# Four 512-column products into PSUM per chunk that nothing reads, in the RWKV state loop of a two-layer encoder

## The chip, the cores and the metric

The kernel runs on one core of a Trainium2 chip. The metric is the device time of one execution in microseconds. The kernel before takes 1540.09 us, the median of 3 runs (1538.73 to 1541.79).

## The reference, cut to what matters

The program computes two pre-norm residual layers on an input of 1024 tokens by 1024 features in fp32. The first layer holds a gated delta rule and windowed attention. The second holds an S5 state space model and RWKV-7 time mixing. The change touches the RWKV-7 state alone, in the second layer: 8 heads of width 64, each with a state S of 64 by 64 that is carried over the tokens.

```python
def step(S, inp):
    r_t, w_t, k_t, v_t, a_t, b_t = inp
    sa = jnp.einsum('bhvk,bhk->bhv', S, a_t)
    S = S * w_t[:, :, None, :] + sa[..., None] * b_t[:, :, None, :] + v_t[..., None] * k_t[:, :, None, :]
    return S, jnp.einsum('bhvk,bhk->bhv', S, r_t)

xs = tuple(jnp.moveaxis(t, 1, 0) for t in (rh, wh, kh, vh, a_vec, b_vec))
_, y = lax.scan(step, jnp.zeros((bsz, H, Dh, Dh), F32), xs)
```

The kernel does not step by token. It takes 8 chunks (NT) of 128 tokens. Inside a chunk the recurrence is a triangular system, whose inverse is prepared ahead; the state is carried from chunk to chunk.

## The kernel before

The 8 heads are split into two halves of 4 heads. One call of `r7_state` handles one half, so it runs twice. Each call stands in a block of programs that share the engines (`side_by_side`): every program is a generator for each engine that yields a due number, and `in_turn` writes out the instructions of all programs of an engine in the order of these numbers. What an engine does in which order is thus fixed when the kernel is built; engines meet through semaphores only.

The first state block holds `r7_state` of the first half and `invert` of the second half's triangular blocks, whose products are those of line 831 and whose vector work sits on DVE and ACT (line 808 among them). The second state block holds `r7_state` of the second half and `r7_finish` of the first (its transposes are line 2563, its long DVE passes lines 2541 and 2545).

What PE does for chunk c, in order, with the line numbers of the profile:

- `from_tokens` (L2382) and the product with the state (L2400) into bank 3, which DVE copies to R (L2450).
- for the next chunk, `turn(c + 1, 0)`: three transposes into bank 2 (L2366), which ACT copies out (L2469), and `pairs(c + 1, 0)`: products of 64 rows (L2376) into banks 6 and 7, which DVE takes with a predicated copy (L2440).
- the solve: 4 products of the inverted blocks with R into bank 4 (L2410). ACT copies the solved rows to SA with the sign changed (L2482).
- `turn(c + 1, 1)`, the first output products (L2419), `pairs(c + 1, 1)`.
- PE waits for SA (`sa_out`) and then makes the state's increase (L2425, L2426), the rest of the outputs (L2382 and L2431). DVE adds to S and scales it (L2459, L2462), ACT copies the outputs (L2488).

The two places that the change touches are these:

```python
def turn(c, j):
    if c or j:
        pe.wait_ge(tok_out, 2 * c + j)
    for i, src in enumerate((x.b, x.k, x.v)):
```

```python
yield 10 * c + 6
pe.wait_ge(sa_out, c + 1)
for j in range(2):
    nc.tensor.matmul(solve[:, j, :], tok[j][c % 2][:, 1, :], tok[j][c % 2][:, 2, :], start=True, stop=False)
```

`co.hot_r` is a rounded fp32 (fp32r) tile of 128 by 32 with a single one in each row; it stays in SBUF for the whole program. The kernel before has products whose weights are one of its columns, spread to 128 (L1041, L1042, L686, L687).

Of the kernel before, what the change touches and what calls it, by code (L numbers as in the profile page):

```python
# [19 lines left out]
D, T, P = 1024, 1024, 128  # L20
# [138 lines left out]
def bc(ap, n):  # L159

    p, a = ap.shape
    return ap.rearrange("p (a o) -> p a o", o=1).to_broadcast([p, a, n])
# [2174 lines left out]
def r7_state(co, x):  # L2337

    nc = co.nc
    half = x.half
    mask = co.at(A_CST + C_M4, (3, P)).bitcast(I32)
    ident = co.at(A_CST + C_ID, (P,))
    tok = [[co.at(A_T + 384 * (2 * j + i), (3, P)) for i in range(2)] for j in range(2)]
    S, R, SA = (co.at(A_T + 1536 + 256 * i, (2, P)) for i in range(3))
    zeroed, turned, tok_out, pairs_made, kept, rs, r_out, solved, sa_out, ys, y_out, grown, added, updated = (  # L2350
        co.sem(f"r7s{half}_{y}") for y in ("zeroed", "turned", "tok_out", "pairs_made", "kept", "rs", "r_out", "solved", "sa_out", "ys", "y_out", "grown", "added", "updated"))
    both = lambda b: co.ps[:, b, 0:2 * P].rearrange("p (j t) -> p j t", j=2)
    turns, read, solve, out = co.ps[:, 2, 0:3 * P], both(3), both(4), both(5)
    scores = lambda h: co.ps[:, 6 + h % 2, 0:3 * P]
    halves = [slice(0, 64), slice(64, 128)]

    def gpsimd(pool):
        yield -1
        nc.gpsimd.memset(S, 0.0).then_inc(zeroed, 1)

    def tensor(pe):
        def turn(c, j):
            if c or j:
                pe.wait_ge(tok_out, 2 * c + j)
            for i, src in enumerate((x.b, x.k, x.v)):
                last = nc.tensor.transpose(turns[:, i * P:(i + 1) * P], src[:, j, c * P:(c + 1) * P], ident)  # L2366
            last.then_inc(turned, 1)

        def pairs(c, j):
            ct = slice(c * P, (c + 1) * P)  # L2370
            for a, rows in enumerate(halves):
                h = 2 * j + a
                if c or j:
                    pe.wait_ge(kept, 4 * c + h - 1)
                for i, (key, query) in enumerate(((x.b, x.r), (x.k, x.kk), (x.k, x.r))):
                    last = nc.tensor.matmul(scores(h)[:, i * P:(i + 1) * P], key[rows, j, ct], query[rows, j, ct], start=True, stop=True)  # L2376
                last.then_inc(pairs_made, 1)

        def from_tokens(c, into, score, first):
            for j in range(2):  # L2380
                for h, cols in enumerate(halves):
                    nc.tensor.matmul(into[:, j, cols], x.ring[c % 2][:, 2 * j + h, score, :], tok[j][c % 2][:, 2, cols], start=first and j == 0 and h == 0, stop=False)  # L2382

        yield -1
        turn(0, 0)
        pairs(0, 0)
        turn(0, 1)
        pairs(0, 1)
        pe.wait_ge(zeroed, 1)
        for c in range(NT):  # L2390
            ct = slice(c * P, (c + 1) * P)
            ring = x.ring[c % 2]
            yield 10 * c
            pe.wait_ge(tok_out, 2 * c + 2)
            pe.wait_ge(kept, 4 * c + 4)
            from_tokens(c, read, 1, True)
            if c:
                pe.wait_ge(updated, 2 * c)
            for j in range(2):
                last = nc.tensor.matmul(read[:, j, :], x.kk[:, j, ct], S[:, j, :], start=False, stop=j == 1)  # L2400
            last.then_inc(rs, 1)
            if c + 1 < NT:
                yield 10 * c + 1
                turn(c + 1, 0)
                pairs(c + 1, 0)
            yield 10 * c + 3
            pe.wait_ge(r_out, c + 1)
            for j in range(2):
                for h, cols in enumerate(halves):
                    last = nc.tensor.matmul(solve[:, j, cols], x.n_st[:, 4 * c + 2 * j + h, :], R[:, j, cols], start=True, stop=True)  # L2410
            last.then_inc(solved, 1)
            if c + 1 < NT:
                yield 10 * c + 4
                turn(c + 1, 1)
            yield 10 * c + 5
            if c:
                pe.wait_ge(y_out, c)
            for j in range(2):
                nc.tensor.matmul(out[:, j, :], x.r[:, j, ct], S[:, j, :], start=j == 0, stop=False)  # L2419
            if c + 1 < NT:  # L2420
                pairs(c + 1, 1)
            yield 10 * c + 6
            pe.wait_ge(sa_out, c + 1)
            for j in range(2):
                nc.tensor.matmul(solve[:, j, :], tok[j][c % 2][:, 1, :], tok[j][c % 2][:, 2, :], start=True, stop=False)  # L2425
                last = nc.tensor.matmul(solve[:, j, :], tok[j][c % 2][:, 0, :], SA[:, j, :], start=False, stop=True)  # L2426
            last.then_inc(grown, 1)
            from_tokens(c, out, 2, False)
            for j in range(2):
                for h, cols in enumerate(halves):  # L2430
                    last = nc.tensor.matmul(out[:, j, cols], ring[:, 2 * j + h, 0, :], SA[:, j, cols], start=False, stop=j == 1 and h == 1)  # L2431
            last.then_inc(ys, 1)

    def vector(dve):
        def keep(c, j):
            if c >= 2:
                dve.wait_ge(ys, c - 1)
            for h in (2 * j, 2 * j + 1):
                dve.wait_ge(pairs_made, 4 * c + h + 1)
                nc.vector.copy_predicated(x.ring[c % 2][:, h, :, :], mask, scores(h).rearrange("p (s t) -> p s t", s=3)).then_inc(kept, 1)  # L2440

        yield -1
        keep(0, 0)
        keep(0, 1)
        for c in range(NT):
            yield 10 * c + 1
            dve.wait_ge(rs, c + 1)
            if c:
                dve.wait_ge(solved, c)
            nc.vector.tensor_copy(R, read).then_inc(r_out, 1)  # L2450
            if c + 1 < NT:
                yield 10 * c + 3
                keep(c + 1, 0)
                yield 10 * c + 6
                keep(c + 1, 1)
            yield 10 * c + 7
            dve.wait_ge(grown, c + 1)
            for d in halves:
                nc.vector.tensor_tensor(S[d, :, d], S[d, :, d], solve[d, :, d], ALU.add).then_inc(added, 1)  # L2459
            for h, d in enumerate(halves):  # L2460
                dve.wait_ge(added, 2 * c + h + 1)
                nc.vector.tensor_tensor(S[d, :, d], S[d, :, d], bc(x.scale[d, :, c], 64), ALU.mult).then_inc(updated, 1)  # L2462

    def scalar(act):
        def take(c, j):
            act.wait_ge(turned, 2 * c + j + 1)
            if c >= 2:
                act.wait_ge(ys, c - 1)
            nc.scalar.activation(tok[j][c % 2], turns.rearrange("p (i t) -> p i t", i=3), ACT.Copy).then_inc(tok_out, 1)  # L2469

        yield -1
        take(0, 0)
        take(0, 1)
        for c in range(NT):
            if c + 1 < NT:
                yield 10 * c + 2
                take(c + 1, 0)
            yield 10 * c + 4
            act.wait_ge(solved, c + 1)
            if c:  # L2480
                act.wait_ge(ys, c)
            nc.scalar.activation(SA, solve, ACT.Copy, scale=-1.0).then_inc(sa_out, 1)  # L2482
            if c + 1 < NT:
                yield 10 * c + 5
                take(c + 1, 1)
            yield 10 * c + 8
            act.wait_ge(ys, c + 1)
            nc.scalar.activation(x.kk[:, :, c * P:(c + 1) * P], out, ACT.Copy).then_inc(y_out, 1)  # L2488

    return dict(gpsimd=gpsimd, tensor=tensor, vector=vector, scalar=scalar)  # L2490

# [132 lines left out]
```

## Time and profile before

| | |
|---|---|
| median of 3 runs | 1540.09 us (1538.73 to 1541.79) |
| the profiled execution's own time | 1553.57 us |
| its span, first to last instruction | 1551.8 us |
| busy in the span | PE 1323.6 us (85%), weight loads 1107.5 us (71%), DVE 897.5 us (58%), ACT 478.6 us (31%) |
| mean granted TensorE clock | 0.891 |
| first state block on PE | 1236.06 us to 1359.08 us |
| second state block on PE | 1360.12 us to 1443.70 us |

### The profile page before, as it was taken

How to read it: one execution, taken by the hardware profiler on the slowest of the kernel's cores; microseconds unless marked ns; L12 is line 12 of the kernel's file. 1: busy time of each engine (PE TensorE's matmuls, PEld its weight loads, DVE VectorE, ACT ScalarE, POOL GpSimd, SP SyncE). 2: the span in 40 equal slices, each digit the busy share in tenths (PEclk: the TensorE clock that was granted, in tenths of full speed). 3: DMA queues.
4: the chain of work that ended last, by engine and by line, in shares of the span. 5: the costliest groups of instructions: out<-in, count | busy, mean ns of one | idle time of the engine just before them, and what ended most of it. 6: DMA issues, size and time to landing. Idle time of an engine off the chain costs nothing. (4 is left out here: it accounts for less than half of the span.)

```text
span 1551.8 us, 20531 instructions
## 1 busy us (share of the span) xinstructions
PE 1323.6 (85%) x8434; PEld 1107.5 (71%) x8434; DVE 897.5 (58%) x1191; ACT 478.6 (31%) x822; POOL 307.6 (20%) x156
## 2 busy tenths in 40 slices
PE   5999999899779869958997999998334698999698
PEld 5677888678569848757886888886122588989587
DVE  5267754920266573158965664943778786255841
ACT  5233244222346650043332212321653312112310
POOL 2232212211023371023211111220301300000330
PEclk9999999989899969979998999999665688579899
DMA  5212112320300041352331435221000000010523
GB/s 180 42 42 65 31 45 69 95 69 14 136 21 1 12 139 58 119 163 68 109 97 54 104 89 163 60 70 68 0 1 1 1 1 2 1 55 1 190 73 118
DMA packets 118710, 101.98 MB, mean 66 GB/s; under 512 B 37144, under 2 KB 102808, under 8 KB 118488
## 3 DMA queue, kind: packets, MB, share of 16 engines
q1 hardware_dynamic: 104984, 81.65, 17.7%
q10 hardware_dynamic: 13632, 19.01, 3.8%
q8 instruction: 67, 1.10, 0.3%
q14 instruction: 27, 0.22, 0.0%
HBM read 74.43 MB, written 24.51 MB: 64 GB/s over the span
## 5 line engine op out<-in xcount | busy, mean ns | idle before, releaser
L167 PE MATMUL banks<-xt_lo,w_hi 128*128 128x512 f32 x816 | 325.8, 399 | 6.7 <-POOL w_lo L488 6.7
L168 PE MATMUL banks<-xt_hi,w_lo 128*128 128x512 f32 x816 | 321.7, 394 | 0.0
L169 PE MATMUL banks<-xt_hi,w_hi 128*128 128x512 f32 x816 | 321.3, 394 | 0.0
L488 POOL TENSOR_TENSOR w_lo<-features,w_hi 128x1024 fp32r<-128x1024 f32 x55 | 149.8, 2724 | 533.8 <-ACT w_hi L497 533.8
L167 PEld LDWEIGHTS banks<-xt_lo,w_hi 128*128 128x128 f32 x816 | 155.9, 191 | 42.8 <-POOL w_lo L488 7.1
L169 PEld LDWEIGHTS banks<-xt_hi,w_hi 128*128 128x128 f32 x816 | 155.6, 191 | 33.4
L168 PEld LDWEIGHTS banks<-xt_hi,w_lo 128*128 128x128 f32 x816 | 156.0, 191 | 31.8
L541 ACT ACTIVATE temporaries<-banks 128x1024 f32<-128x1024 f32 x47 | 56.1, 1193 | 334.7 <-PE banks L169 326.0
L1562 DVE TENSOR_TENSOR temporaries<-temporaries,banks 128x1024 f32<-128x1024 f32 x16 | 19.5, 1221 | 110.2 <-PE banks L169 101.1
L286 PE MATMUL banks<-temporaries,features 128*128 128x128 f32 x256 | 43.1, 340 | 37.8 <-DVE temporaries L263 37.8
L286 PEld LDWEIGHTS banks<-temporaries,features 128*128 128x128 f32 x256 | 40.1, 248 | 40.8 <-DVE temporaries L263 40.8
L497 ACT ACTIVATE w_hi<-features 128x1024 fp32r<-128x1024 f32 x55 | 57.8, 1054 | 27.9 <-PE banks L169 26.7
L167 PE MATMUL banks<-xt_lo,oout_mh 128*128 128x512 f32 x128 | 50.8, 397 | 12.6 <-DVE xt_lo L1557 12.6
L167 PE MATMUL banks<-xt_lo,eout_mh 128*128 128x512 f32 x128 | 51.1, 399 | 6.6 <-DVE xt_lo L1557 6.6
L2440 DVE COPY_PREDICATED big<-constants,banks 128x384 f32<-128x384 int32 x64 | 34.4, 580 | 34.8 <-PE banks L2376 34.4
L831 PE MATMUL banks<-features,big 32*32 32x32 f32 (+1 forms) x448 | 25.1, 249 | 34.3 <-DVE features L788 19.9
L168 PE MATMUL banks<-xt_hi,eout_ml 128*128 128x512 f32 x128 | 50.8, 397 | 0.0
L169 PE MATMUL banks<-xt_hi,eout_mh 128*128 128x512 f32 x128 | 50.8, 397 | 0.0
L2376 PE MATMUL banks<-features 64*128 64x128 f32 x384 | 49.8, 334 | 0.9 <-DVE big L2440 0.7
L168 PE MATMUL banks<-xt_hi,oout_ml 128*128 128x512 f32 x128 | 50.5, 395 | 0.0
L169 PE MATMUL banks<-xt_hi,oout_mh 128*128 128x512 f32 x128 | 50.4, 394 | 0.0
L831 PEld LDWEIGHTS banks<-features,big 32*32 32x32 f32 (+1 forms) x448 | 23.4, 162 | 37.6 <-DVE features L788 21.0
(443 smaller groups left out, 2633.7 us busy)
## 6 DMA issues: line engine op xcount, KB each, us to landing
features<-in_even_w_in SPq DMA_DIRECT2D x26, 512.0 KB, 4.0
features<-in_odd_w_in SPq DMA_DIRECT2D x25, 512.0 KB, 4.4
features<-in_x SPq DMA_DIRECT2D x8, 512.0 KB, 7.7
even_gates<-temporaries ACTq DMA_DIRECT2D x8, 512.0 KB, 2.6
features<-even_gates SPq DMA_DIRECT2D x8, 512.0 KB, 8.5
features<-in_even_w_out SPq DMA_DIRECT2D x8, 512.0 KB, 3.4
temporaries<-in_x SPq DMA_DIRECT2D x8, 512.0 KB, 4.1
h_between_layers<-temporaries SPq DMA_DIRECT2D x8, 512.0 KB, 3.8
```

The source lines that it names most:

```text
L167: nc.tensor.matmul(out, w[0], x[1], start=start, stop=False)
L168: nc.tensor.matmul(out, w[1], x[0], start=False, stop=False)
L169: return nc.tensor.matmul(out, w[0], x[0], start=False, stop=stop)
L286: last = nc.tensor.matmul(co.ps[:, n % 8, k * P:(k + 1) * P], ring[i % deep][:, (4 * h + k) * P:(4 * h + k + 1) * P], diagonal[i % 4], sta ...
L488: nc.gpsimd.tensor_tensor(wl[n % 2], wr[n % NW], wh[n % 2].bitcast(F32), ALU.subtract).then_inc(low, 1)
L497: nc.scalar.activation(wh[n % 2], wr[n % NW], ACT.Copy).then_inc(high, 1)
L541: nc.scalar.activation(to, mine, ACT.Copy, scale=0.5 if kind in ("gate", "turned_gate") else 1.0).then_inc(evacuated, 1)
L831: mm = lambda out, lhs, rhs: nc.tensor.matmul(out, lhs, rhs, start=True, stop=True)
L1562: nc.vector.tensor_tensor(rr[t % 3], rr[t % 3], co.ps[:, 2 * (t % 4):2 * (t % 4) + 2, :].rearrange("p b n -> p (b n)"), ALU.add).then_inc( ...
L2376: last = nc.tensor.matmul(scores(h)[:, i * P:(i + 1) * P], key[rows, j, ct], query[rows, j, ct], start=True, stop=True)
L2440: nc.vector.copy_predicated(x.ring[c % 2][:, h, :, :], mask, scores(h).rearrange("p (s t) -> p s t", s=3)).then_inc(kept, 1)
```

## The change

Each `turn` writes one more product before its transposes, into the same bank 2 with `start=True`, and each chunk writes two into bank 3 just ahead of the wait for SA. A product multiplies a one-hot column, spread to 128 weights, with the 32 columns of the one-hot tile repeated 16 times, that is 512 columns of rounded fp32. Nothing reads the results; the transposes, or the next chunk's first product, overwrite the banks. No semaphore, no other engine and no DMA is touched. In a call of `r7_state` there are 16 turns and 8 chunks, so 16 + 16 = 32 products, and 64 in the program.

```diff
     def tensor(pe):
+        def unread(bank):
+            nc.tensor.matmul(co.ps[:, bank, :].rearrange("p (a b) -> p a b", b=32), co.hot_r[:, 0:1].to_broadcast([P, P]),
+                             co.hot_r.rearrange("p (o b) -> p o b", o=1).to_broadcast([P, 16, 32]), start=True, stop=True)
+
         def turn(c, j):
             if c or j:
                 pe.wait_ge(tok_out, 2 * c + j)
+            unread(2)
             for i, src in enumerate((x.b, x.k, x.v)):
                 last = nc.tensor.transpose(turns[:, i * P:(i + 1) * P], src[:, j, c * P:(c + 1) * P], ident)
             last.then_inc(turned, 1)
...
             if c + 1 < NT:
                 pairs(c + 1, 1)
             yield 10 * c + 6
+            for _ in range(2):
+                unread(3)
             pe.wait_ge(sa_out, c + 1)
```

Lines after the new function are numbered 5 higher in the changed kernel, those from the wait for SA on 7 higher. On PE, from the solve of a chunk in the first state block to the end of its outputs, the kernel before has:

```order
L2410 MATMUL banks<-temporaries,big 128x64 x4
L2366 MATMUL banks<-constants,features 128x128 x3
L2419 MATMUL banks<-temporaries,features 128x128 x2
L2376 MATMUL banks<-features 128x128 x6
L2425 MATMUL banks<-temporaries 128x128
L2426 MATMUL banks<-temporaries 128x128
```

The changed kernel has at the same place (the one-hot tile is the operand of the new rows):

```order
L2415 MATMUL banks<-temporaries,big 128x64 x4
L2363 MATMUL banks<-one_hot 128x512
L2371 MATMUL banks<-constants,features 128x128 x3
L2424 MATMUL banks<-temporaries,features 128x128 x2
L2381 MATMUL banks<-features 128x128 x6
L2363 MATMUL banks<-one_hot 128x512 x2
L2432 MATMUL banks<-temporaries 128x128
L2433 MATMUL banks<-temporaries 128x128
```

One product came in ahead of the turn's transposes, two between the pairs and the state's increase; the order of the others is the same. Where a step of `invert` (L831) falls into this place on PE in the first state block, the changed kernel has:

```order
L2381 MATMUL banks<-features 128x128 x6
L831 MATMUL banks<-features,big 32x32 x32
L2363 MATMUL banks<-one_hot 128x512 x2
L2432 MATMUL banks<-temporaries 128x128
```

There the two products stand behind the products of `invert`, so they also stand behind whatever these wait for.

## Rows read from the trace of the kernel before

**Rows 1.** Stretches of 20 us over both state blocks: busy time by engine (instructions), clock, DMA.
```profile
core 0: us, PE busy (x) PEld busy (x) DVE busy (x) ACT busy (x) POOL busy (x), PEclk, DMA share, GB/s
...
1260.00:1280.00 20.00, 18.15 (x145) 16.83 (x145) 18.92 (x29) 3.45 (x8) 0.00 (x0) 0.91 0.00 1
1280.00:1300.00 20.00, 17.39 (x207) 16.13 (x207) 19.48 (x26) 2.58 (x6) 0.00 (x0) 1.00 0.00 1
1300.00:1320.00 20.00, 17.70 (x238) 16.50 (x237) 7.81 (x15) 6.70 (x11) 0.94 (x1) 0.63 0.01 2
1320.00:1340.00 20.00, 18.71 (x184) 17.31 (x184) 6.08 (x13) 2.44 (x5) 0.00 (x0) 0.50 0.00 1
...
1380.00:1400.00 20.00, 19.88 (x176) 18.74 (x175) 15.14 (x25) 3.46 (x9) 0.00 (x0) 0.99 0.01 2
```
**Rows 2.** Stretches of 4 us at the start of the slow part.
```profile
1304.00:1308.00 4.00, 2.62 (x67) 2.59 (x68) 2.01 (x4) 1.18 (x3) 0.00 (x0) 0.66 0.01 4
1308.00:1312.00 4.00, 4.00 (x22) 4.00 (x20) 1.14 (x4) 0.00 (x0) 0.00 (x0) 0.50 0.00 0
```
**Rows 3.** Timeline, PE, second state block, clock 1.00: start, us, engine, line, operands, count.
```profile
1416.12 0.49 PE L2425 MATMUL banks<-temporaries 128*128 128x128 f32 x2
...
1423.67 1.26 PE L2376 MATMUL banks<-features 64*128 64x128 f32 x12
1424.86 0.49 PE L2425 MATMUL banks<-temporaries 128*128 128x128 f32 x2
```
**Rows 4.** Timeline, ACT, the same chunk: the copy of the solved rows to SA.
```profile
1422.99 0.38 ACT L2482 ACTIVATE temporaries<-banks 128x256 f32<-128x256 f32 x1 [1.73 <-PE banks L2410]
```
**Rows 5.** Timeline, PE, first state block, its last chunks; in brackets idle time and what ended it.
```profile
1298.66 1.20 PE L831 MATMUL banks<-features,big 32*32 32x32 f32 x64 [0.60 <-DVE features L788]
...
1305.38 1.92 PE L831 MATMUL banks<-features,big 32*32 32x32 f32 x64 [2.26 <-ACT features L808]
1307.22 0.80 PE L2425 MATMUL banks<-temporaries 128*128 128x128 f32 x2
...
1327.77 0.79 PE L2425 MATMUL banks<-temporaries 128*128 128x128 f32 x2
...
1334.44 1.94 PE L831 MATMUL banks<-features,big 64*64 64x64 f32 x16 [1.29 <-ACT features L808]
...
1345.87 0.64 PE L2425 MATMUL banks<-temporaries 128*128 128x128 f32 x2
...
1355.78 3.30 PE L831 MATMUL banks<-big,features 64*64 64x64 f32 x29
1360.12 0.88 PE L2366 MATMUL banks<-constants,features 128*128 128x128 f32 x3 [1.04 <-PEq L338]
```
**Rows 6.** Waits, 1260 to 1300: us in total, times, longest.
```profile
PE banks L2410 <- DVE temporaries L2450: 2.8, 2, 1.4
PE banks L2400 <- DVE temporaries L2462: 0.9, 2, 0.6
```
**Rows 7.** Timeline, PE, an earlier projection: products of 512 columns at either clock.
```profile
142.74 0.39 PE L168 MATMUL banks<-xt_hi,w_lo 128*128 128x512 f32 x1
...
145.69 0.39 PE L169 MATMUL banks<-xt_hi,w_hi 128*128 128x512 f32 x1
...
149.67 0.63 PE L168 MATMUL banks<-xt_hi,w_lo 128*128 128x512 f32 x1
...
153.94 0.63 PE L169 MATMUL banks<-xt_hi,w_hi 128*128 128x512 f32 x1
```
**Rows 8.** Line 1042, one-hot weights with 512 columns: durations in ns, least, median, most.
```profile
L1042 PE MATMUL banks<-k_rows_hi,one_hot x8: 388/396/398, 163.1 to 177.3; 128*128 128x512 f32 x8
```
**Rows 9.** Timeline, PE, second state block where the clock rises.
```profile
1378.13 0.79 PE L2425 MATMUL banks<-temporaries 128*128 128x128 f32 x2
...
1381.04 1.06 PE L2431 MATMUL banks<-temporaries,big 128*128 128x64 f32 x8
```

## The prediction

> **What bounds the kernel now.** I looked first at the granted clock in stretches of 20 us over the two state blocks, since the change adds nothing but TensorE work there. Four things are to be seen in [rows 1]. From 1280 to 1300 the clock is 1.00 and DVE is busy 19.48 of 20 us: there the vector work of `invert` sets the pace beside the state. From 1300 to 1320 the clock falls to a mean of 0.63, and from 1320 to 1340 it is 0.50 while PE is busy 18.71 of 20 and DVE 6.08: now PE sets the pace, at half speed. From 1380 the clock is back at 0.99.
>
> The stretches of 4 us then give the lower end of this slow part [rows 2]: the clock falls inside 1304 to 1308, and from 1308 PE is busy 4.00 of 4 us at 0.50. What PE did before: it stood idle 2.26 us for an ACT copy of `invert` before the products that start at 1305.38 [rows 5]. The rise lies between 1378.13 and 1381.04, the stretch in which the state's increase, four fp32 products of 128 columns, followed the pairs without a gap [rows 9]: two of its four rows take 0.79 us for two records where they take 0.49 at clock 1.00 [rows 3]. So some 75 us, from about 1305 to 1380, ran at 1.2 GHz although PE was hardly idle.
>
> Next, what a chunk costs at either clock. At 1.00 in the second block it is 1424.86 - 1416.12 = 8.74 us [rows 3]. At 0.50 in the first block it is 1327.77 - 1307.22 = 20.55 us [rows 5], with two blocks of 64 records of `invert` that take 1.92 us each slow and 1.20 us fast [rows 5]. Without these the slow chunk is 20.55 - 3.84 = 16.7 us. The fast one is 0.523 of it, so work that turns from slow to fast gives back 0.477 of its slow time.
>
> **What the products cost.** The nearest row for one product is a stream of 512-column fp32r products [rows 7]. At clock 1.00, thirteen starts lie in 145.69 - 142.74 = 2.95 us, 0.227 us each; at 0.50 ten lie in 153.94 - 149.67 = 4.27 us, 0.427 us each. Their records last 0.39 us because successive ones overlap; the step between starts is what they take from PE. The form with one-hot weights has the same record length, 396 ns in the median [rows 8], so I take the same step for it. All 64 at the fast step are 14.5 us, all at the slow one 27.3 us.
>
> The Trainium skill, "TensorE: Matmul & The Clock Gate", section "Back-to-back issue gap", gives about 131 ns for such a product in a sustained stream. The trace disagrees, with 227 ns at clock 1.00 [rows 7]. By the page's figure 64 products would be an estimated 8.4 us.
>
> Which of them are hidden? Two per chunk stand ahead of the wait for SA. PE does not wait there: the copy to SA ends at 1422.99 + 0.38 = 1423.37 [rows 4], while PE's pairs run from 1423.67 for 1.26 us and the state's increase starts at 1424.86 [rows 3], 1.5 us after SA is there. So in the second block these two lie wholly on PE's path, and so do those in the turns, for PE goes from one group to the next. Behind them stand the increase of S and all that follows from it, on DVE too; they wait as long as PE does. In the first block, from 1260 to 1300, PE waits 2.8 us for DVE's copy of R and 0.9 us for its scaling of S [rows 6]; DVE's long passes set the pace there, and a later PE meets them with less waiting. Bounds of what these waits hide: 0 and 3.7 us; I take 2.5, nearer to the upper end since DVE is busy 19.48 of 20 us [rows 1].
>
> Sum of the cost. First block, prologue and chunks 0 to 4: 2 + 20 = 22 products at 0.227, and three of them at the slow step before the clock's first rise, 5.0 + 0.6 - 2.5 hidden = 3.1 us. Its chunks 5 to 7 have 4 + 4 + 2 = 10 products, two of them slow: 2.7 us. The second block has 32: six ahead of the clock's rise at 0.427 and 26 at 0.227: 2.6 + 5.9 = 8.5 us. Together 14.3 us. The bounds are 64 x 0.227 - 3.7 = 10.8 us and 27.3 us.
>
> **What the clock can give back.** The edit removes nothing, so a gain can only come from the clock. Two products of 512 columns now stand in each chunk directly ahead of the increase of S, where the clock rose in [rows 9]. I expect the clock still to fall at the 2.26 us wait, since the new products come in behind the products that wait [rows 5], and to rise again about there instead of at 1380. In the profiled execution the chunk of 20.55 us would then be 8.74 + 2 x 1.20 = 11.1 us, 9.4 less, of which I leave 2.0 to the time until the rise. The next, 1345.87 - 1327.77 = 18.10 us with a wait of 1.29 for ACT, gives (18.10 - 1.29) x 0.477 = 8.0 us. The rest of the block, 1345.87 to 1355.78 + 3.30 = 1359.08, gives 13.21 x 0.477 = 6.3 us; it ends in products of 64 by 64 that kept the clock at 0.50 in this trace, so I take half, 3.1 us. Sum 7.4 + 8.0 + 3.1 = 18.5 us. The second block starts at 1360.12 and was slow until about 1380 [rows 9], some 20 us, worth 9.5 us. It has only one new product in each turn there before the first two in a row, which come where the clock rose anyway; I take a quarter, 2.4 us. Together 20.9 us. The bounds are 0, if the products do not move the clock, and 9.4 + 8.0 + 6.3 + 9.5 = 33.2 us.
>
> **The sum.** 1553.57 - 20.9 + 14.3 = 1547.0 us. This is against the profiled execution's own time; its span of 1551.8 us has 1.77 us around it. The median of the runs, 1540.09 us, lies 13.48 us below. At 0.477 that is what 28 us less of the slow stretch would make. I read it so: where the clock rises again hangs on small shifts, the runs shown left the slow stretch earlier than the profiled execution, and the products take out what the executions differ in. Then the changed kernel lands at 1547 us in both, 6.9 us (0.45%) above the median: of 20.9 us that the products can give back, 13.5 are already there in the runs.
>
> **The rivals.**
> - Faster: the 13.5 us lie elsewhere in the program, and the runs hold the same slow stretch as the trace. Then the gain is whole: 1540.09 + 14.3 - 20.9 = 1533.5 us. It is decided at the end of the first state block: if over 14.3 / 0.477 = 30 us of slow time there and after it are in the runs and end, the change is faster. For it: the three runs agree within 3.1 us, which speaks against a stretch of chance length. Against it: nothing in the rows shows 13.5 us elsewhere, and a fall of the clock is the largest thing in the trace that can differ from one execution to another.
> - No change: half of the 13.5 us lies in this stretch. 1540.09 - 6.6 + 6.7 = 1540.2 us.
> - The products cost time and do not move the clock: the clock stayed at 0.50 through stretches in which PE was busy 4.00 of 4 us [rows 2], so an engine that is already busy may gain nothing by more work. Then they cost the 14.3 us, and some 2 more because more of them run slow: 1556 us. The Trainium skill, same page, section "What's actually happening", says that a monitor sets the clock by how busy PE has been recently. By that rule a full PE would be fast without the products; this trace disagrees as far as the busy time of its rows is a measure, 4.00 of 4 at 0.50 [rows 2].
>
> **How the numbers follow.** The likeliest case, slower at 1547 us, has 0.42; the faster rival 0.28; no change 0.19; the products alone 0.11. Faster or slower by over 0.2% (3.1 us, about what a measurement of this kernel can tell from none) thus have 0.28 and 0.53, and the stretch between 0.19. The range goes from just under the faster rival, 1532 us, to just over the last one, 1557 us; the likeliest case alone spans 1542.6 to 1552.6 us, by the bounds of what is hidden (1.2 us less to 2.5 more) and of what the end of the first block gives (3.2 less to 3.1 more).
>
> **What the changed profile would show.** 64 rows of 128x512 at the new line, 0.227 us apart from their neighbours at clock 1.00. In the second block, a chunk of 8.74 + 4 x 0.227 = 9.65 us at clock 1.00 between the starts of the state's increase, without a wait ahead of it; a chunk of 8.8 would show the two products hidden. From 1260 to 1300 less PE waiting for the copy of R. A clock that falls near the 2.26 us wait and is back at 1.00 within one chunk, where it was 0.50 for 75 us; if it stays at 0.50 there, the gain is wrong. If it stays at 1.00 also through the products of 64 by 64 and the start of the second block, the gain is up to 33.2 us, and the prediction is wrong on the other side, as it is if the runs hold the slow stretch in full.

## The result and the profile after

The changed kernel takes 1532.14 us, the median of 22 runs (1524.59 to 1548.16), against 1542.15 us for the kernel before, again of 22 runs (1533.39 to 1553.83). The ratio is 0.9927 with a 95% interval of 0.9907 to 0.9946: faster by 0.7%, where I had forecast slower by 0.45%. The time is that of the rival I gave 0.28, 1533.5 us. The ratios here and below are worked out from the fast executions alone and are not the quotients of the medians.

The clock itself moved in the executions timed, and not in the profiled ones alone: the mean granted clock is 0.905 to 0.921 in the 22 runs of the changed kernel (median 0.917), and 0.887 to 0.908 in the 66 runs of the kernel before beside the experiments (medians 0.896 to 0.899).

The changed kernel in stretches of 20 us over both state blocks, with the columns of [rows 1]:

```profile
1240.00:1260.00 20.00, 19.52 (x150) 17.83 (x151) 15.97 (x37) 2.62 (x6) 0.00 (x0) 0.90 0.00 1
1260.00:1280.00 20.00, 19.48 (x162) 17.73 (x162) 19.48 (x26) 3.50 (x8) 0.00 (x0) 1.00 0.00 1
1280.00:1300.00 20.00, 16.84 (x245) 15.26 (x243) 18.00 (x24) 5.81 (x10) 0.94 (x1) 0.97 0.01 2
1300.00:1320.00 20.00, 17.35 (x310) 15.99 (x309) 7.47 (x17) 4.49 (x9) 0.00 (x0) 0.93 0.01 2
1320.00:1340.00 20.00, 19.52 (x170) 18.25 (x168) 3.94 (x9) 3.14 (x6) 0.00 (x0) 0.68 0.01 2
1340.00:1360.00 20.00, 18.43 (x154) 16.48 (x155) 11.53 (x19) 3.55 (x8) 0.31 (x1) 1.00 0.29 106
```

The stretch at 0.50 of [rows 1] is gone; what is left of it shows in 0.93 and 0.68. The timeline of PE at the wait for ACT, and where the first block ends:

```profile
1294.54 1.26 PE L2381 MATMUL banks<-features 64*128 64x128 f32 x12
1297.79 1.29 PE L831 MATMUL banks<-features,big 32*32 32x32 f32 x64 [1.98 <-ACT features L808]
1299.01 1.22 PE L2363 MATMUL banks<-one_hot 128*128 128x512 f32 x2
1300.03 0.63 PE L2432 MATMUL banks<-temporaries 128*128 128x128 f32 x2
...
1303.67 1.06 PE L2387 MATMUL banks<-temporaries,big 128*128 128x64 f32 x8
...
1319.02 1.78 PE L831 MATMUL banks<-features,big 64*64 64x64 f32 x16 [1.29 <-ACT features L808]
1320.73 1.97 PE L2387 MATMUL banks<-temporaries,big 128*128 128x64 f32 x8
...
1330.14 1.20 PE L2363 MATMUL banks<-one_hot 128*128 128x512 f32 x2
1331.14 0.63 PE L2432 MATMUL banks<-temporaries 128*128 128x128 f32 x2
...
1332.85 1.02 PE L2387 MATMUL banks<-temporaries,big 128*128 128x64 f32 x8
...
1337.64 1.99 PE L831 MATMUL banks<-big,features 64*64 64x64 f32 x29
1340.67 0.48 PE L2363 MATMUL banks<-one_hot 128*128 128x512 f32 x1 [1.04 <-PEq L338]
1340.99 0.49 PE L2371 MATMUL banks<-constants,features 128*128 128x128 f32 x3
1341.41 1.26 PE L2381 MATMUL banks<-features 64*128 64x128 f32 x12
```

The wait of 2.26 us in [rows 5] is 1.98 us, and the clock falls there, as forecast: the records of L2432 have their slow length, 0.63 us (0.38 at full clock, below). It is back within that chunk, as forecast too: the 8 records of L2387 take 1.06 us at 1303.67. What I had not forecast is a second fall at a later wait for ACT, the 1.29 us ahead of 1319.02, after which the same 8 records take 1.97 us. That one ends behind the next two products as well, those of the last chunk (1.02 us at 1332.85). In the kernel before, the clock stayed at 0.50 past the same places until 1380 [rows 9]. And the next block's prologue starts at full clock: its three transposes take 0.49 us where they took 0.88 [rows 5], and the 29 records of 64 by 64 take 1.99 us where they took 3.30.

The products' price, from the second block of the changed kernel:

```profile
1361.83 0.74 PE L2363 MATMUL banks<-one_hot 128*128 128x512 f32 x2
1362.40 0.38 PE L2432 MATMUL banks<-temporaries 128*128 128x128 f32 x2
...
1370.37 1.26 PE L2381 MATMUL banks<-features 64*128 64x128 f32 x12
1371.56 0.74 PE L2363 MATMUL banks<-one_hot 128*128 128x512 f32 x2
1372.14 0.38 PE L2432 MATMUL banks<-temporaries 128*128 128x128 f32 x2
```

The chunk is 1372.14 - 1362.40 = 9.74 us, against 8.74 in [rows 3]: 0.25 us for each of its four products. None of the four is hidden, those ahead of the wait for SA included. In the first block the waits for DVE hide some, as forecast: PE waits for it 4.3 us from 1250 to 1292 in the kernel before and 2.0 us from 1244 to 1284 in the changed one.

Now the two profiles against each other. The program falls into three parts: up to the first product of the state blocks, the state blocks, and what follows to the end of the span. The state blocks of the kernel before begin at 1236.06 us and those of the changed kernel at 1222.68:

```profile
1222.68 0.47 PE L2363 MATMUL banks<-one_hot 128*128 128x512 f32 x1 [4.11 <-PEq L338]
```

That is 13.4 us ahead of the change, in code that it does not touch. The blocks themselves take 1443.70 - 1236.06 = 207.6 and 1422.43 - 1222.68 = 199.8 us (the latter to the last record of L2438), 7.9 less. The rest is 108.1 us in both. 13.4 + 7.9 is the whole difference of the spans, 1551.8 - 1530.5 = 21.3.

### The profile page after: what moved, and what is told of

The parts are those of the page before. It is cut to its first block and busy times, and to the rows that moved or that the text cites. A ratio compares the mean times of both kernels' runs of the same rounds, so it can differ in the third digit from the quotient of the medians.

```text
span 1530.5 us, 20659 instructions
## 1 busy us (share of the span) xinstructions
PE 1305.6 (85%) x8498; PEld 1087.1 (71%) x8498; DVE 893.8 (58%) x1191; ACT 478.8 (31%) x822; POOL 307.6 (20%) x156
## 5 line engine op out<-in xcount | busy, mean ns | idle before, releaser
L286 PE MATMUL banks<-temporaries,features 128*128 128x128 f32 x256 | 36.9, 306 | 36.2 <-DVE temporaries L263 36.2
L286 PEld LDWEIGHTS banks<-temporaries,features 128*128 128x128 f32 x256 | 34.2, 216 | 38.9 <-DVE temporaries L263 38.9
L831 PE MATMUL banks<-features,big 32*32 32x32 f32 (+1 forms) x448 | 20.5, 225 | 33.6 <-DVE features L788 19.2
L588 DVE TENSOR_TENSOR features<-temporaries 128x1024 f32<-128x1024 f32 x13 | 15.9, 1224 | 56.4 <-ACT temporaries L541 56.4
L1557 DVE TENSOR_TENSOR xt_lo<-features,xt_hi 128x1024 fp32r<-128x1024 f32 x16 | 45.1, 2866 | 4.9 <-ACT xt_hi L1520 4.9
```

Source lines behind the costliest of these rows:

```text
L286: last = nc.tensor.matmul(co.ps[:, n % 8, k * P:(k + 1) * P], ring[i % deep][:, (4 * h + k) * P:(4 * h + k + 1) * P], diagonal[i % 4], sta ...
L588: link(nc.vector.tensor_tensor(dst, x[:, 3:3 + T], x[:, 4:4 + T], ALU.subtract))
L831: mm = lambda out, lhs, rhs: nc.tensor.matmul(out, lhs, rhs, start=True, stop=True)
L1557: nc.vector.tensor_tensor(wl[:, k, :], wr[k % 3], wh[:, k, :].bitcast(F32), ALU.subtract).then_inc(low_w, 1)
```

## The experiments

"Start" is the first product of the state blocks on PE in that run's profile, "first" and "second" are the lengths of the two state blocks, from the first product of one to that of the next and to the last product; all in us, all read from the timeline of PE. "Clock" is the granted clock over the first and the second block. Medians are of the runs timed, with the kernel before beside them on the same chip; the other columns are of one execution each.

| kernel | median | before | ratio (95%) | start | first | second | clock |
|---|---|---|---|---|---|---|---|
| before | 1542.15 | | | 1236.06 | 124.1 | 83.6 | 0.72, 0.88 |
| before, second profile | 1543.12 (one run) | | | 1217.30 | 133.8 | 82.2 | 0.64, 0.90 |
| before, third profile | 1538.89 (one run) | | | 1221.35 | 124.1 | 83.6 | 0.72, 0.88 |
| changed kernel | 1532.14 | 1542.15 | 0.9927 (0.9907 to 0.9946) | 1222.68 | 118.0 | 81.8 | 0.84, 1.00 |
| changed, second profile | 1534.39 (one run) | | | 1218.58 | 124.2 | 81.8 | 0.78, 1.00 |
| first block alone | 1526.43 | 1544.73 | 0.9896 (0.9854 to 0.9938) | 1217.14 | 114.8 | 74.8 | 0.87, 1.00 |
| second block alone | 1547.19 | 1544.73 | 1.0024 (0.9996 to 1.0052) | 1221.76 | 124.1 | 87.3 | 0.72, 0.92 |
| late chunks | 1533.48 | 1544.73 | 0.9937 (0.9909 to 0.9964) | 1226.96 | 122.8 | 80.5 | 0.74, 0.94 |
| first block, 32 rows | 1570.29 | 1541.21 | 1.0163 (1.0127 to 1.0199) | 1226.99 | 152.4 | 90.7 | 0.63, 0.80 |
| first block, turns | 1532.07 | 1541.21 | 0.9917 (0.9886 to 0.9948) | 1218.79 | 113.6 | 83.6 | 0.85, 0.88 |
| first block, waits | 1540.03 | 1541.21 | 0.9990 (0.9963 to 1.0017) | 1227.46 | 118.9 | 89.7 | 0.80, 0.81 |
| first block, turns twice | 1541.62 | 1542.81 | 1.0000 (0.9973 to 1.0028) | 1224.92 | 123.9 | 83.6 | 0.78, 0.88 |
| first block, turns and last wait | 1525.14 | 1542.81 | 0.9906 (0.9870 to 0.9942) | 1220.94 | 110.4 | 83.5 | 0.89, 0.88 |
| first block, 256 columns | 1539.72 | 1542.81 | 0.9982 (0.9957 to 1.0008) | 1218.61 | 123.8 | 83.6 | 0.77, 0.88 |

**The kernel before, twice more.** No edit.

> The kernel before, unchanged, profiled once more. If the 13.4 us by which the changed kernel's state blocks began earlier (first row of PE at 1222.68 against 1236.06 us) are a difference between executions, the first row of the state blocks moves by several us against 1236.06. If they belong to the change, it stays within 1 us of 1236.06. For the state blocks themselves (1236.06 to 1443.70, 207.6 us): if the stretch at clock 0.50 is a property of the kernel, it is there again over most of the last third of the first block and the blocks take 203 to 212 us; if it was a chance of one execution, they take 195 or less.

> The kernel before, a third profile. Theory (where the clock falls and rises in the first state block and ahead of it hangs on small shifts from one execution to the next): the first row of the state blocks lies anywhere from 1217 to 1237 us, the state blocks take 200 to 220 us with 45 us or more at clock 0.50, and the second block has 10 us or more at 0.50 at its start, as in both profiles so far (20.3 and 17.2 us).

The timeline of PE at the start of the state blocks, second profile and then third:

```profile
1217.30 0.52 PE L2366 MATMUL banks<-constants,features 128*128 128x128 f32 x3 [4.13 <-PEq L338]
```
```profile
1221.35 0.52 PE L2366 MATMUL banks<-constants,features 128*128 128x128 f32 x3 [4.09 <-PEq L338]
```

The same code reaches this point at 1217.30, 1221.35 and 1236.06 us. In the third profile the state blocks are those of the first, 207.65 us in both and clock 0.51 over these 76 us:

```profile
1290.00:1366.00 76.00, 72.23 (x632) 67.22 (x632) 21.05 (x42) 10.48 (x21) 0.31 (x1) 0.51 0.08 29
```

Yet that execution takes 1538.89 us, as the median does. So the 13.48 us by which the first profile exceeded the median lie ahead of the state blocks, and the runs do hold the slow stretch.

The two traces also show where those microseconds arise. The same instructions, a product of [rows 7] (149.67 there) and a pass of DVE, in the third profile, in the first and in the third again:

```profile
144.88 0.40 PE L168 MATMUL banks<-xt_hi,w_lo 128*128 128x512 f32 x1
```
```profile
738.24 2.29 DVE L1641 TENSOR_TENSOR features<-features 128x2048 f32<-128x2048 f32 x1
```
```profile
723.60 2.29 DVE L1641 TENSOR_TENSOR features<-features 128x2048 f32<-128x2048 f32 x1
```

At the DVE pass the first profile is 14.64 us behind, and it stays so: the lead at the state blocks is 14.71. Ahead of it and behind it, first profile and then third:

```profile
0.00:720.00 720.00, 621.75 (x3837) 516.22 (x3837) 368.20 (x508) 260.72 (x533) 174.07 (x99) 0.93 0.24 72
720.00:1236.00 516.00, 415.38 (x2487) 335.01 (x2485) 360.91 (x446) 160.40 (x190) 105.12 (x44) 0.87 0.22 65
```
```profile
0.00:705.00 705.00, 611.43 (x3835) 506.65 (x3836) 363.82 (x506) 260.12 (x533) 174.17 (x99) 0.95 0.25 73
705.00:1221.00 516.00, 415.68 (x2489) 335.37 (x2487) 361.20 (x447) 160.58 (x191) 105.11 (x44) 0.87 0.22 65
```

By these clocks an estimated 100 of the first 720 us are at the lower level in the first profile, and 70 of 705 in the third. At the 0.477 of the prediction the 30 us between them are worth 14.3 us, about what is missing. The product of [rows 7] stands in such a place: 0.63 us long in the first profile, 0.40 in the third.

The second profile shows another pattern: slow at the start of the blocks as well, clock 0.51 from 1217 to 1269, and its blocks take 215.9 us, above the 203 to 212 expected. The stretch at the end of the first block and the start of the second is slow here too, so all three profiles have it.

```profile
1217.00:1269.00 52.00, 50.93 (x247) 46.96 (x248) 29.19 (x60) 5.85 (x13) 1.36 (x3) 0.51 0.00 1
...
1317.00:1368.00 51.00, 47.86 (x303) 44.44 (x297) 14.10 (x26) 6.45 (x13) 0.31 (x1) 0.53 0.12 42
```

**The changed kernel once more.** No edit.

> The changed kernel, unchanged, profiled once more. Theory: the state blocks take 192 to 204 us (199.8 before) with the second block at clock 1.00 from its start or slow for less than the 17 to 20 us of the kernel before; the first row of the state blocks lies from 1217 to 1237 us as it does in the kernel before. Rival (the pattern of the clock in the blocks is one execution's chance): 205 us or more.

The state blocks take 124.2 + 81.8 = 205.9 us: over the expected 204, and in the rival's 205 or more. The second block is the same in both profiles, at full clock from its start, as the theory had it. The first is not: 118.0 and 124.2 us. So chance has a part in the first block, and none shows in the second. In this profile the clock falls at the same two waits for ACT (2.00 and 1.29 us) and rises behind the products ahead of a wait for SA both times, but the first time only a chunk later:

```profile
1290.00:1318.00 28.00, 27.33 (x351) 24.85 (x352) 6.78 (x15) 4.04 (x8) 0.00 (x0) 0.52 0.01 2
1322.00:1335.00 13.00, 13.00 (x74) 12.11 (x73) 1.37 (x3) 1.57 (x3) 0.00 (x0) 0.50 0.00 1
```

**One block alone.**

```diff
-            unread(2)
+            if half == 0:
+                unread(2)
...
-            for _ in range(2):
+            for _ in range(2 if half == 0 else 0):
                 unread(3)
```

The run of the second block alone has `half == 1` in both places.

> The 32 products of the first state block alone. Theory (the products end the slow stretch at the end of the first block; in the second block they only cost): the second block is without the cost of its 32 products, 7 us at the fast step, but its start is slow again for 10 to 20 us, which costs 5 to 9.5; time within 4 us of the changed kernel's 1532. Rival (the clock in the second block stays up by itself once the first block ends at 1.00): the start is fast, and the time is 7 us under the changed kernel, 1525.

> The 32 products of the second state block alone. Theory (the gain is made at the end of the first block): the slow stretch of the first block is there again, and the time is 0 to 5 us over the kernel before, since 7 us are paid and up to 9.5 come back at the start of the second block. Rival (most of the gain is at the start of the second block, which runs at 1.00 in the changed kernel): 3 us or more under the kernel before.

The rival held for the first, the theory for the second. With the products in the first block alone, its end and the start of the second block look so:

```profile
1328.88 1.99 PE L831 MATMUL banks<-big,features 64*64 64x64 f32 x29
1331.90 0.52 PE L2372 MATMUL banks<-constants,features 128*128 128x128 f32 x3 [1.04 <-PEq L338]
1332.35 1.26 PE L2382 MATMUL banks<-features 64*128 64x128 f32 x12
```

The second block has no such product, starts at full clock and takes 74.8 us, 8.8 less than in [rows 5]'s execution. That profile is of the fastest of the six runs, 1516.64 us; whether the second block starts so in the others is not shown. With the products in the second block alone that block takes 87.3 us, the stretch at 0.50 stands in the first as before, and the time is 0.24% over the kernel before, at the edge of what the runs tell.

```profile
1291.00:1359.00 68.00, 64.77 (x591) 59.89 (x592) 15.48 (x33) 9.09 (x18) 0.31 (x1) 0.50 0.09 32
```

So the 32 products of the first block make the gain, and those of the second add none. Without the latter the kernel takes 1526.43 us; it beats the changed one, 0.9896 against 0.9927, though the intervals overlap.

**Late chunks alone.**

```diff
-            unread(2)
+            if (c >= 6) if half == 0 else (c <= 1):
+                unread(2)
...
-            for _ in range(2):
+            for _ in range(2 if ((c >= 5) if half == 0 else (c == 0)) else 0):
```

> The products only where the trace of the kernel before is at clock 0.50: in the first block from chunk 5's wait for SA on, in the second block in the prologue, the turns of chunk 1 and the wait of chunk 0; 8 and 6 products, 14 of 64. Theory (products where the clock is up only cost): the gain stays and 50 x 0.227 = 11 us of cost less what was hidden goes; 5 to 9 us under the changed kernel. Rival (products all along are needed to keep the clock up): falls at other places, the time is that of the changed kernel or more.

(The edit has 16 products, 10 and 6.) The rival held: the time is that of the changed kernel. The late stretch is fast, 0.99, but the block's start is slow for 52 us, as in the second profile of before:

```profile
1227.00:1279.00 52.00, 51.23 (x249) 47.23 (x250) 29.55 (x60) 5.83 (x13) 1.36 (x3) 0.51 0.00 1
...
1309.00:1350.00 41.00, 37.05 (x645) 34.23 (x643) 17.01 (x35) 11.78 (x21) 0.94 (x1) 0.99 0.01 2
```

The second block starts slow in this profile as well, its clock is 0.94 and not 1.00. This is the slowest of the 12 runs, 1540.25 us. That the products in the early chunks, which I had booked as cost alone, earn too would explain why leaving them out saves nothing, but one such profile does not show it.

**Products over 32 rows**, against those of the first block alone.

```diff
-co.hot_r[:, 0:1].to_broadcast([P, P]),
-co.hot_r.rearrange("p (o b) -> p o b", o=1).to_broadcast([P, 16, 32])
+co.hot_r[0:32, 0:1].to_broadcast([32, P]),
+co.hot_r[0:32, :].rearrange("p (o b) -> p o b", o=1).to_broadcast([32, 16, 32])
```

> As the products of the first block alone (1526.4 us), with the same 512 columns and the same places, but each multiplies the first 32 of the 128 rows. It should take PE the same 0.227 us at the fast step and 0.427 at the slow one. Theory (the gain is the clock's, and needs products that use the whole array): the clock goes as in the kernel before, and the time is 0 to 7 us over that of the kernel before. Rival (it is the later time of the instructions, or PE being held busy, that keeps the clock up): within 4 us of 1526.

The sign was right and the size far off: 1.6% or 25 us over the kernel before by the ratio (29 by the medians), not 0 to 7.

```profile
1227.00:1286.00 59.00, 58.23 (x252) 48.76 (x252) 27.43 (x58) 5.85 (x13) 1.36 (x3) 0.51 0.00 1
1286.00:1323.00 37.00, 34.99 (x379) 29.54 (x378) 33.59 (x45) 8.44 (x16) 0.94 (x1) 1.00 0.01 2
1323.00:1415.00 92.00, 88.91 (x644) 80.41 (x645) 25.28 (x47) 11.72 (x24) 0.31 (x1) 0.50 0.07 24
```

PE is busier than with the full products, 58.23 of 59 us and 88.91 of 92, and the clock is 0.50 in both stretches. The six runs agree with the profile: their mean clock is 0.861 to 0.887, under that of the kernel before. Holding PE busy, or shifting what follows, is therefore not what raised the clock. The control is not exact: such a product takes more of PE. At the low clock it is 1230.66 - 1229.94 = 0.72 us to the next start, against 1220.49 - 1219.90 = 0.59 for the full one in the same place:

```profile
1229.94 0.79 PE L2363 MATMUL banks<-one_hot 32*128 32x512 f32 x1
1230.66 0.90 PE L2372 MATMUL banks<-constants,features 128*128 128x128 f32 x3
```
```profile
1219.90 0.79 PE L2363 MATMUL banks<-one_hot 128*128 128x512 f32 x1
1220.49 0.84 PE L2372 MATMUL banks<-constants,features 128*128 128x128 f32 x3
```

At the low clock a single one of these products takes up to 0.73 us to the next start and a pair 1.15, so all 32 cost at most 16 x 0.73 + 8 x 1.15 = 20.9 us; the rest of the 25 us goes with more time at the low clock (0.63 and 0.80 in the table, against 0.72 and 0.88).

**Which place, how much.** In the first block: the turns' 16 products (without the two ahead of the wait), the 16 ahead of the wait for SA (without the turns'), the turns' doubled, the turns' with the last chunk's two, and all 32 with 256 columns. The edits for the last three:

```diff
+            for _ in range(2 if half == 0 else 0):
+                unread(2)
...
+            for _ in range(2 if half == 0 and c == NT - 1 else 0):
+                unread(3)
...
-co.ps[:, bank, :].rearrange("p (a b) -> p a b", b=32)
+co.ps[:, bank, 0:256].rearrange("p (a b) -> p a b", b=32)
-.to_broadcast([P, 16, 32])
+.to_broadcast([P, 8, 32])
```

> In the first block, the 16 products of the turns alone, without those ahead of the wait for SA. Theory (the clock rises at the two products in a row that stand directly ahead of the increase of S): most of the gain is lost, 2 to 6 us under the kernel before. Rival (it is the amount of the products, wherever they stand): half to three quarters of the 18 us stay, 9 to 13 us under the kernel before.

> In the first block, the 16 products ahead of the wait for SA alone. Theory (these two in a row end the slow stretches): the gain of the first block's products stays, 16 to 20 us under the kernel before, a little more than with all 32 since 16 products of 0.227 us, 3.6 us at most, are not paid. Rival (amount): 9 to 13 us under it.

> In the first block, two products in each turn (32) and none ahead of the wait for SA. Theory (a product helps where it stands beside the transposes and the 64-row pairs, at which the clock stayed low, and little ahead of the increase of S): the time of the 32 products of the first block at both places, 1526, or up to 5 us less. Rival (the two places are needed together, since one alone leaves the other's stretch slow): 1530 to 1536, as the turns' 16 alone or more.

> In the first block the 16 products of the turns, and two ahead of the wait for SA in the last chunk alone, which has no turn. Theory (with the turns alone the clock fell in the last chunk and stayed down over the block's end and the first 20.3 us of the second block; the last two keep it up there): the second block starts at clock 1.00, up to 9.7 us come back, 1523 to 1527. Rival (the last chunk falls anyway at the products of 64 by 64): 1532, as the turns' alone.

> The 32 products of the first block with 256 columns in place of 512, half the PE time each. Theory (the amount decides where the clock rises): the gain is between that of none and that of 512 columns, 1530 to 1538. Rival (the places decide, not the amount): 1522 to 1526, the gain of the first block's products and 3 us less of cost.

My theory of the first two fell. The products ahead of the increase of S, where I had seen the clock rise, gain 0.1% alone, which is none by the interval; those of the turns gain 0.8%. The rival, that the amount alone decides, fits the turns and not the waits. That the turns are the place fell in turn: doubled there they gain nothing, 1541.62 against 1542.81, and in the one profile of it the block's start is slow again (first block 123.9 us).

With the last chunk's two added to the turns' 16 the time is 1525.14 us, as expected. By the ratios, 0.9906 and 0.9917, it is not told apart from the turns alone, and the reason was wrong: the second block still starts at 0.50, and in the profiles it is the first block that is shorter, 110.4 against 113.6 us.

```profile
1310.00:1331.00 21.00, 20.16 (x175) 18.89 (x173) 4.30 (x9) 3.14 (x6) 0.00 (x0) 0.67 0.00 1
1331.00:1351.00 20.00, 18.92 (x92) 16.80 (x93) 7.39 (x11) 2.35 (x5) 0.31 (x1) 0.50 0.29 106
```

The clock did come up behind the last two products, and then fell between the blocks: the products of 64 by 64 take 1.99 us, as at full clock, and the next transposes 0.87.

```profile
1328.29 1.99 PE L831 MATMUL banks<-big,features 64*64 64x64 f32 x29
1331.32 0.87 PE L2372 MATMUL banks<-constants,features 128*128 128x128 f32 x3 [1.04 <-PEq L338]
```

With 256 columns the gain is 0.2%, within the interval, and the time is over the theory's 1530 to 1538 and far over the rival's 1522 to 1526: the places alone do not make the gain.

## Why the prediction was wrong

**The step that failed** is the reading of the 13.48 us: "the runs shown left the slow stretch earlier than the profiled execution, and the products take out what the executions differ in". Of the two places the third profile of the kernel before excludes the one I chose: the same state blocks, to 0.01 us, in an execution of 1538.89 us that reached them 14.7 us earlier. A difference in the clock's falls it is, as I had guessed, but in the first 720 us of the program. I set "nothing in the rows shows 13.5 us elsewhere" against the rival; one profile cannot show what differs between executions, and that was no evidence; [rows 7] even held one of the places. Starts from 1217 to 1236 us stand in all profiles of the table, and that of the profile I worked from is the latest of them. With the 13.48 us ahead of the blocks, my own sum gives 1540.09 - 6.6 = 1533.5 us, the rival's time.

**The sum of the state blocks was nearly right, by two errors that cancel.** I had 14.3 - 20.9 = -6.6 us; the first pair of profiles gives -7.9, and the medians differ by 10.0.

- Price of a product: 0.227 us forecast, 0.25 measured, none hidden in the second block. The Trainium skill's figure of 131 ns ("TensorE: Matmul & The Clock Gate", section "Back-to-back issue gap") is half of what the chunk shows.
- Cost in the second block: 8.5 us forecast; with the block at full clock from its start it takes 81.8 us with the products and 74.8 without, 7 us.
- Gain at the start of the second block: I took 2.4 of 9.5 us. It is whole in both profiles of the changed kernel: 83.6 - 74.8 = 8.8 us. The clock rose ahead of the products of 64 by 64 and did not fall at them.
- Gain in the first block: I took 18.5 us with a cost of 5.8, net 12.7. The pair gives 124.1 - 118.0 = 6.1, and the changed kernel's second profile gives none. The mechanism is there, its size was not: 18.5 us stand for 39 us less at the lower clock, and by the table's clocks the first block has an estimated 69 us of it before and 38 and 55 in the changed kernel's two profiles. The 31 and 15 us less are worth 15 and 7 at 0.477. I had not counted the second fall, nor that the clock can take a chunk longer to rise; and the start of the block can be slow as well, for 52 us in the second profile of the kernel before, and at 0.54 from 1222 to 1244 in the first of the changed one.
- One reading was loose: of the four rows of the increase behind 1378.13 [rows 9] only the first takes 0.79 us, the others 0.63 to 0.64. No term of the sum hangs on it.

**The rival that the products leave the clock alone** is excluded for full products by the clock of the 22 runs, and by the two signs of the same edit: products over 32 rows in the first block cost 1.6%, those over 128 gain 1.0%.

**Open.** Which 16 or 32 products suffice, and by what rule. The first block's length differs between executions of one kernel by up to 10 us (124.1 and 133.8), and a pattern in one profile is one draw. That doubled turns gain nothing over 12 runs has no explanation here. Why the clock falls between the blocks with some placements and not with others is open too. The starts of the state blocks differ by 19 us between executions of the kernel before, and by 4 between the two of the changed kernel; why the clock falls more often in the earlier code in one execution than in another was not tested.

## What to carry to other kernels

Take a second profile of the kernel before costing a change to TensorE's clock: an execution that is 1% off the median can be off in code that the change does not touch, and the part of the program around the change is compared with itself. A product that nobody reads can pay where the clock would be low for long (here in the first of two blocks), and costs about 0.25 us each where it is up already. Try more than one placement: of the six in the first block with products over 128 rows, three gain nothing (the waits alone, the turns doubled, 256 columns). Look also at the stage behind: the clock that one stage ends with can decide how the next one starts, so a gain can lie in a stage that has none of the products.

## What was not expected of the hardware

- PE can be busy 58.23 of 59 us, partly with products of 512 columns over 32 rows, at clock 0.51 throughout, and the kernel is then 1.6% slower than without these products.
- The clock stays at 1.00 through the 64 by 64 products when it was up before (1.99 us for 29 records), and at 0.50 when it was down (3.30 us). At the block boundary behind them, with 1.04 us of idle PE, it stays up in three profiles (the changed kernel twice, the first block alone) and falls within 2 us of it in four (late chunks, waits, turns and last wait, 256 columns).
- Two executions of one kernel can differ by 14.7 us at the same instruction with about 30 us more at the lower clock ahead of it.
- A product of 32 rows takes no less of PE than one of 128: 0.72 us to the next start at the low clock against 0.59.
